# Loading x and the first two weight units in smaller pieces, and summing the squares of x later

## The chip, the core and the metric

The kernel runs on one core of a Trainium2 chip. The metric is the device time of one execution in microseconds (us), taken as the median of repeated runs. The engines are TensorE (PE in the profile; PEld is its weight load), VectorE (DVE), ScalarE (ACT), GpSimd (POOL, almost unused here) and SyncE (SP), which issues nearly all DMAs. Engines run their own programs in order and wait for each other on semaphores.

## What is computed

Two transformer-like blocks over 256 tokens of width 1024, all in fp32. Only the start of the first block matters here:

```python
h = rmsnorm(x, norm_mix[l])
(fq, fk, fv, ff, gq, gk, gv, gb, ga, gz, sq, sk, sv, gates) = split_projection(h @ w_in[l])
...
qkv = jax.nn.silu(causal_dwconv(jnp.concatenate([gq, gk, gv], axis=-1), gdn_conv[l]))
```

with

```python
y = xf * lax.rsqrt(jnp.mean(xf * xf, axis=-1, keepdims=True) + EPS)
return (y * g.astype(jnp.float32)).astype(x.dtype)
```

After that come attention branches, a gated delta rule, cross attention, an FFN, a second mixer and a mixture of 64 experts whose weights are streamed from memory.

## The kernel before

**Dense units.** Every dense product is cut into weight units of 128 x 2048 words (1 MB), named in the list UNITS in the order in which TensorE takes them: gq0, gq1, gk0, gk1, gv0, gv1, gz0, gz1, fq0, fq1 and so on. SP loads a unit into a slot of `raw` (five slots). ScalarE rounds it to a high part (`w_high`, three slots), VectorE subtracts to get the low part (`w_low`), and TensorE multiplies three times for each of 8 chunks of the width and 2 halves of the outputs: high by high (L359), weight high by input low (L360), weight low by input high (L361). So a unit is 48 matmuls of 128 x 256, a chunk of a unit is 6.

**The first four units.** gq0, gq1, gk0 and gk1 do not wait for the norm: their input is `m_gained`, x times the gain, again as a high part (ScalarE, L1141) and a low part (VectorE, L1670). The factor 1/rms is multiplied in afterwards by `conv_scaled` on VectorE (L1706). gq0 and gq1 are split in pieces: WEIGHT_PIECES says that gq0 is rounded in 4 quarters (`first_high`, L1136, and `first_low`, L1700) and gq1 in 2 halves, and TensorE's `unit_in_pieces` waits for each piece and for each chunk of x. While it waits for the first loads, TensorE runs 84 matmuls on zeros (L454).

**The norm.** ScalarE squares x in four steps (`squares`, L1099). TensorE sums the squares in `group_sums` (L426, 8 matmuls, 16 in the trace), ScalarE copies that out (`keep_sums`, L1086), TensorE finishes in `total` (L433, one matmul, two in the trace), ScalarE takes the root (`mean_root`, L1092), VectorE inverts it (`inverse_root`, L1632). Before the change `group_sums` stands ahead of chunk 4 of gq1 and `total` ahead of chunk 6.

**VectorE's order after that** is fixed by its program: the reciprocal, `conv_scaled` of gq0, the low parts of gk1 and gv0 (L1687), the normalised input `h` (L1654) with its low part (L1651), `conv_scaled` of gq1, the low part of gv1, the convolution of gq (L1736), `conv_scaled` of gk0 and gk1, the low part of gz0, and the convolutions of gk and gv with the low parts of gz1, fq0 and fq1 between them. Units from gv0 on take `h` as input.

**SP's order at the start**: half of x, half of gq0, the other half of x, the other half of gq0, then gq1, the first constants (372 KB), gk0, gk1, gv0, more constants. From unit 5 on a load waits until the unit five places ahead is done. ScalarE's queue loads the small constants with the gains (164 KB), without which x cannot be scaled.

**The experts.** In the second half of the time each expert's weights (6 MB) are loaded into one of four slots, and a load waits until TensorE has finished with the expert in that slot.

Of the kernel before, what the change touches and what calls it, by code (L numbers as in the profile page):

```python
# [82 lines left out]
def program(nc, c1_in, c2_in, sm_in, rb_in, x_in, mem_in, dense_in, rows_w_in, router_w_in, final_w_in, experts_in, out):  # L83
    with ExitStack() as ctx:
        sems = {}

        def sem(name):
            if name not in sems:
                sems[name] = ctx.enter_context(nc.semaphore(name))
            return sems[name]  # L90
# [207 lines left out]
        def place(name):  # L298

            return (ORDER[name] - LAST - 1) % RAW  # L300
# [4 lines left out]

        WEIGHT_PIECES = {UNITS[0]: 4, UNITS[1]: 2}

# [41 lines left out]
        def _(pe):  # L349
# [70 lines left out]
            def group_sums(name, sq=sq):  # L420

                ps = aux.fill(pe, f"ms_{name}")
                for k in range(DC):
                    pe.wait_ge(sem("squares"), quarter(name, k // 2))
                    g = 32 * (k % 4)
                    ins = mm(ps[g:g + 32, 0:T], C("ones", n=32), sq[:, k, :], start=(k < 4), stop=(k >= 4))  # L426
                ins.then_inc(sem("group_sums"), 1)
# [44 lines left out]
            pe.wait_ge(sem("consts_loaded"), 16)  # L472
            unit_in_pieces("gq1", {4: lambda: group_sums("mix"), 6: lambda: total("mix")})
            unit("gk0", m_gained); unit("gk1", m_gained)
            unit("gv0", HI, split_input("mix"), by_chunk=True); unit("gv1")
# [580 lines left out]
        def _(act):  # L1056
# [73 lines left out]
            warmed[0] += 1  # L1130
            act.wait_ge(sem("small_loaded"), 16)

# [4 lines left out]
            for q in range(4):  # L1137
                if q % 2 == 0:
                    act.wait_ge(sem(f"x_loaded{q // 2}"), 16)
                for k in range(2 * q, 2 * q + 2):  # L1140
                    ac(m_gained[0][:, k, :], x[:, k, :], ACT.Copy, scale=S_("norm_mix", k)).then_inc(sem("gained_high"), 1)  # L1141
                if q % 2 == 0:
                    act.wait_ge(sem("first_half_loaded") if q == 0 else loaded(UNITS[0])[0], 16)
                first_high(UNITS[0], q)
            act.wait_ge(*loaded(UNITS[1]))
            first_high(UNITS[1], 0)
            squares("mix", x, lambda q: (sem(f"x_loaded{q // 2}"), 16))
            first_high(UNITS[1], 1)
            w_next[0] = 2
# [466 lines left out]
        def _(dve):  # L1616
# [75 lines left out]
            V.memset(warm_out[0:1, :], 1.0).then_inc(sem("warm_ready"), 1)  # L1692
            dve.wait_ge(sem("small_loaded"), 16)

# [15 lines left out]
            for q in range(4):  # L1710
                if q % 2 == 0:
                    dve.wait_ge(sem(f"x_loaded{q // 2}"), 16)
                for k in range(2 * q, 2 * q + 2):
                    gained_low("mix", x, "norm_mix", m_gained, k)
                first_low(UNITS[0], q)
            first_low(UNITS[1], 0); first_low(UNITS[1], 1)
            w_next[0] = 2
# [682 lines left out]
        def _(sp):  # L2400
            for hf in range(2):
                c = slice(hf * DC // 2, (hf + 1) * DC // 2)
                sp.dma_start(x[:, c, :], x_in[:, c, :]).then_inc(sem(f"x_loaded{hf}"), 16)
                c = slice(hf * UNIT // 2, (hf + 1) * UNIT // 2)
                sp.dma_start(raw[:, place(UNITS[0]), c], dense_in[0][:, c]).then_inc(
                    sem("first_half_loaded") if hf == 0 else loaded(UNITS[0])[0], 16)
            def load_part(e, at, n, dst, landed):
# [13 lines left out]
            for n, name in enumerate(UNITS):  # L2421
# [7 lines left out]
                if n >= RAW:  # L2429
                    sp.wait_ge(*done[UNITS[n - RAW]])  # L2430
                if n == 0:
                    continue
# [273 lines left out]
```

## Time and profile before

| what | us |
|---|---|
| median of 3 runs | 1598.35 (1597.69 to 1598.38) |
| the profiled execution, its own time | 1596.86 |
| its span, first to last instruction | 1595.1 |
| TensorE busy | 1285.8 (81%) |
| VectorE busy | 611.3 (38%) |
| ScalarE busy | 473.4 (30%) |
| mean granted TensorE clock | 0.926 |

Positions below are us from the start of the span. "Busy" is time in which an engine executes; a matmul's row shows a duration that overlaps with its neighbours, so starts are compared. A bracket at the end of a row gives the idle time ahead of that instruction and what ended it. The granted clock is a share of 2.4 GHz.

### The profile page before, as it was taken

Reading aid. Unit: us, or ns where it says so; the run is one execution under the profiler, and the core shown is the slowest. Engines: PE = TensorE matmul, PEld = TensorE weight load, DVE = VectorE, ACT = ScalarE, POOL = GpSimd, SP = SyncE. Lnnn points to the kernel's source line nnn. Section 1 sums busy time; section 2 is a strip of 40 time slices with the busy share of each in tenths; the row PEclk is TensorE's granted clock in tenths of the full one; section 3 lists DMA queues with packets and bytes.
Section 4 is the critical chain, followed back from the end, with each engine's and each line's share of the span. In section 5 each row is a group of like instructions: output and inputs, shape, how many; then the busy total and the mean of one; then the engine's idle time right before and its main releaser. Section 6 shows DMA issues by size and latency. Waiting matters only on the chain.

```text
span 1595.1 us, 31991 instructions
## 1 busy us (share of the span) xinstructions
PE 1285.8 (81%) x14098; PEld 1006.6 (63%) x14098; DVE 611.3 (38%) x986; ACT 473.4 (30%) x767; POOL 0.2 (0%) x4
## 2 busy tenths in 40 slices
PE   9999999999999999998676576575675666656656
PEld 9999999999999999985333343342342333333333
DVE  6967657777977777831100010010110110110101
ACT  6855575466644465421000000000000000000001
POOL 0000000000000000000000000000000000000000
PEclk9999999999999999999988898798798897888888
DMA  8442234444566656899999999999999999999997
GB/s 338 159 151 101 94 133 158 168 177 171 179 240 239 252 182 212 309 351 425 439 434 431 433 433 434 431 431 433 434 429 433 434 434 434 434 434 434 433 428 314
DMA packets 31099, 518.94 MB, mean 325 GB/s; under 512 B 3632, under 2 KB 3760, under 8 KB 6576
## 3 DMA queue, kind: packets, MB, share of 16 engines
q1 hardware_dynamic: 30240, 516.64, 78.9%
q10 hardware_dynamic: 784, 1.22, 0.3%
q8 instruction: 57, 0.93, 0.2%
q14 instruction: 18, 0.15, 0.0%
HBM read 515.75 MB, written 1.05 MB: 324 GB/s over the span
## 4 chain that ended last, share of the span: by engine, by line
PE 53%; DMA 39%; DVE 5%; ACT 2%; issue 1%; SPq 0%; DVEq 0%; ACTq 0%
DMA e_all<-experts 39%; PE psum L359 11%; PE psum L360 11%; PE psum L361 11%; PE psum L988 7%; PE psum L1033 4%; PE psum L1041 2%; DVE w_low L1687 1%; PE psum L595 1%; PE psum L1018 1%; ACT x_actT L1600 1%; DVE x_yb L2375 1%; DVE a_gdn_qk L1736 1%; DMA w_raw<-dense 1%; PE psum L964 0%
## 5 line engine op out<-in xcount | busy, mean ns | idle before, releaser
L988 PE MATMUL psum<-e_all,x_xt 128*32 128x256 f32 x4096 | 292.9, 449 | 219.6 <-DMA e_all<-experts 219.6
L988 PEld LDWEIGHTS psum<-e_all,x_xt 128*32 128x32 f32 x4096 | 144.0, 128 | 358.1 <-DMA e_all<-experts 234.7
L359 PE MATMUL psum<-h_high,w_high 128*128 128x256 f32 x864 | 245.9, 285 | 1.0 <-DVE w_low L1687 1.0
L360 PE MATMUL psum<-h_low,w_high 128*128 128x256 f32 x864 | 242.7, 281 | 0.0
L361 PE MATMUL psum<-h_high,w_low 128*128 128x256 f32 x864 | 242.6, 281 | 0.0
L1687 DVE TENSOR_TENSOR w_low<-w_raw,w_high 128x2048 fp32r<-128x2048 f32 x99 | 226.0, 2289 | 29.3 <-ACT w_high L1124 21.9
L1124 ACT ACTIVATE w_high<-w_raw 128x2048 fp32r<-128x2048 f32 x99 | 189.2, 1914 | 62.2 <-PE psum L361 50.1
L2375 DVE COPY x_yb<-psum 128x256 f32<-128x256 f32 x64 | 27.2, 425 | 423.5 <-PE psum L1033 423.5
L359 PEld LDWEIGHTS psum<-h_high,w_high 128*128 128x128 f32 x864 | 162.7, 188 | 8.1 <-issue 3.8
L360 PEld LDWEIGHTS psum<-h_low,w_high 128*128 128x128 f32 x864 | 162.8, 188 | 0.1
L361 PEld LDWEIGHTS psum<-h_high,w_low 128*128 128x128 f32 x864 | 162.8, 188 | 0.0
L1033 PE MATMUL psum<-e_all,x_actT 128*32 128x256 f32 x2048 | 124.0, 382 | 29.6 <-ACT x_actT L1600 29.6
L2373 DVE TENSOR_TENSOR x_act<-x_sil,psum 128x128 f32<-128x128 f32 x64 | 18.2, 285 | 325.7 <-ACT x_sil L1596 325.7
L1596 ACT ACTIVATE x_sil<-psum 128x128 f32<-128x128 f32 x64 | 17.9, 279 | 417.0 <-PE psum L988 417.0
L1598 ACT ACTIVATE x_scat<-psum 128x256 f32<-128x256 f32 x64 | 24.5, 383 | 297.2 <-PE psum L1018 295.4
L1033 PEld LDWEIGHTS psum<-e_all,x_actT 128*32 128x32 f32 x2048 | 60.4, 109 | 76.0 <-ACT x_actT L1600 33.6
L1041 PE MATMUL psum<-x_yb,x_scat 32*128 32x256 f32 x1024 | 73.3, 400 | 35.0 <-DVE x_yb L2375 35.0
L1041 PEld LDWEIGHTS psum<-x_yb,x_scat 32*128 32x128 f32 x1024 | 46.2, 184 | 67.2 <-DVE x_yb L2375 65.8
L964 PEld LDWEIGHTS psum<-x_s,x_htok 128*128 128x128 f32 x512 | 58.5, 192 | 6.0 <-issue 5.8
L964 PE MATMUL psum<-x_s,x_htok 128*128 128x128 f32 x512 | 61.9, 279 | 0.0
L359 PE MATMUL psum<-act_high,w_high 128*128 128x256 f32 x176 | 49.4, 281 | 0.0
L360 PE MATMUL psum<-act_low,w_high 128*128 128x256 f32 x176 | 49.4, 281 | 0.0
(462 smaller groups left out, 1904.2 us busy)
## 6 DMA issues: line engine op xcount, KB each, us to landing
e_all<-experts SPq DMA_DIRECT2D x54, 6144.0 KB, 44.9
w_raw<-dense SPq DMA_DIRECT2D x100, 1024.0 KB, 4.8
e_all<-experts SPq DMA_DIRECT2D x11, 2048.0 KB, 24.3
e_all<-experts SPq DMA_DIRECT2D x17, 1024.0 KB, 7.8
e_all<-experts SPq DMA_DIRECT2D x3, 4096.0 KB, 22.8
e_all<-experts SPq DMA_DIRECT2D x2, 1536.0 KB, 8.3
e_all<-experts SPq DMA_DIRECT2D x1, 2560.0 KB, 9.4
all_c_late<-c SPq DMA_DIRECT2D x1, 2048.0 KB, 19.5
```

The costliest lines, as they stand in the source:

```text
L359: mm(ps, w[0], src[0], start=start, stop=False, **kw)
L360: mm(ps, w[0], src[1], start=False, stop=False, **kw)
L361: return mm(ps, w[1], src[0], start=False, stop=stop, **kw)
L964: last = mm(psum[:, bank, i * P:(i + 1) * P], X["htok"][:, t, c * P:(c + 1) * P], X["s"][:, t, :], start=(t == 0), stop=(t == TT - 1))
L988: last = mm(half(psum[32 * s:32 * s + 32, GU_BANK[j % 2], 0:256], P), X["xt"][:, k, CAP * j:CAP * (j + 1)], expert_gu(j, k)[:, :, s * P:(s ...
L1033: last = mm(psum[32 * s:32 * s + 32, 7, 0:256], X["actT"][:, CAP * c:CAP * (c + 1)], expert_dn[j][:, c, s * T:(s + 1) * T], start=(c == 0) ...
L1041: last = mm(psum[:, s, t * T:(t + 1) * T], X["scat"][32 * s:32 * s + 32, t * P:(t + 1) * P], X["yb"][32 * s:32 * s + 32, :], start=False, ...
L1124: ac(high(w), raw[:, place(w), :], ACT.Copy).then_inc(sem("w_high"), 1)
L1598: ac(X["scat"], psum[:, 7, 256:512], ACT.Copy).then_inc(sem("scatter_kept"), 1)
L1687: V.tensor_tensor(low(w), raw[:, place(w), :], high(w).bitcast(F32), ALU.subtract).then_inc(sem("w_low"), 1)
L2373: V.tensor_tensor(X["act"], X["sil"], psum[:, GU_BANK[j % 2], P:2 * P], ALU.mult).then_inc(sem("e_act"), 1)
L2375: V.tensor_copy(X["yb"], psum[:, 7, 0:256]).then_inc(sem("e_y"), 1)
```

## The change

SP loads x and gq0 as two quarters each, then the second halves of both, then gq1 as two halves. A quarter of x and a quarter of gq0 share a semaphore (`start_loaded0`, `start_loaded1`), the second half of x has `x_half_loaded`, the first half of gq1 `second_half_loaded`. ScalarE rounds a quarter of gq0 ahead of the two chunks of x of that quarter, not after them, and VectorE follows in the same order. gq1 is rounded in four quarters. The squares of x come after all four. `group_sums` stands ahead of chunk 7 of gq1, `total` in gk0 between its two halves. Two waits of VectorE (small constants, x) go, since ScalarE's results imply them.

```diff
--- before.py
+++ after.py
@@ -303,7 +303,7 @@
             n = place(name)
             return sem(f"unit_loaded{n}"), 16 * (1 + len([u for u in UNITS[:ORDER[name]] if place(u) == n]))
 
-        WEIGHT_PIECES = {UNITS[0]: 4, UNITS[1]: 2}
+        WEIGHT_PIECES = {UNITS[0]: 4, UNITS[1]: 4}
 
         def pieces(n):
 
@@ -470,8 +470,8 @@
                 done[name] = proj.full(name)
             unit_in_pieces("gq0", {})
             pe.wait_ge(sem("consts_loaded"), 16)
-            unit_in_pieces("gq1", {4: lambda: group_sums("mix"), 6: lambda: total("mix")})
-            unit("gk0", m_gained); unit("gk1", m_gained)
+            unit_in_pieces("gq1", {7: lambda: group_sums("mix")})
+            unit("gk0", m_gained, between=lambda: total("mix")); unit("gk1", m_gained)
             unit("gv0", HI, split_input("mix"), by_chunk=True); unit("gv1")
 
             pe.wait_ge(sem("late_consts_loaded"), 48)
@@ -1128,24 +1128,29 @@
             act.wait_ge(sem("warm_ready"), 2)
             ac(warm_out[0:1, 0:1], warm_out[0:1, 15:16], ACT.Sqrt)
             warmed[0] += 1
-            act.wait_ge(sem("small_loaded"), 16)
 
             def first_high(name, q):
 
                 n = UNIT // WEIGHT_PIECES[name]
                 ac(high(name)[:, q * n:(q + 1) * n], raw[:, place(name), q * n:(q + 1) * n], ACT.Copy).then_inc(sem("w_high"), 1)
             for q in range(4):
-                if q % 2 == 0:
-                    act.wait_ge(sem(f"x_loaded{q // 2}"), 16)
+                if q < 2:
+                    act.wait_ge(sem(f"start_loaded{q}"), 32)
+                else:
+                    act.wait_ge(sem("x_half_loaded"), 16)
+                    act.wait_ge(loaded(UNITS[0])[0], 16)
+                first_high(UNITS[0], q)
+                if q == 0:
+                    act.wait_ge(sem("small_loaded"), 16)
                 for k in range(2 * q, 2 * q + 2):
                     ac(m_gained[0][:, k, :], x[:, k, :], ACT.Copy, scale=S_("norm_mix", k)).then_inc(sem("gained_high"), 1)
-                if q % 2 == 0:
-                    act.wait_ge(sem("first_half_loaded") if q == 0 else loaded(UNITS[0])[0], 16)
-                first_high(UNITS[0], q)
+            act.wait_ge(sem("second_half_loaded"), 16)
+            first_high(UNITS[1], 0)
+            first_high(UNITS[1], 1)
             act.wait_ge(*loaded(UNITS[1]))
-            first_high(UNITS[1], 0)
-            squares("mix", x, lambda q: (sem(f"x_loaded{q // 2}"), 16))
-            first_high(UNITS[1], 1)
+            first_high(UNITS[1], 2)
+            first_high(UNITS[1], 3)
+            squares("mix", x, lambda q: (sem("x_half_loaded"), 16))
             w_next[0] = 2
             ahead(UNITS[0], 2)
             keep_sums("mix")
@@ -1690,7 +1695,6 @@
 
             V.memset(warm_zero, 0.0).then_inc(sem("warm_ready"), 1)
             V.memset(warm_out[0:1, :], 1.0).then_inc(sem("warm_ready"), 1)
-            dve.wait_ge(sem("small_loaded"), 16)
 
             def first_low(name, q):
 
@@ -1708,12 +1712,11 @@
                 proj.release(dve, f"{nm}{u}")
                 dve.sem_inc(sem("up_scaled"), 1)
             for q in range(4):
-                if q % 2 == 0:
-                    dve.wait_ge(sem(f"x_loaded{q // 2}"), 16)
+                first_low(UNITS[0], q)
                 for k in range(2 * q, 2 * q + 2):
                     gained_low("mix", x, "norm_mix", m_gained, k)
-                first_low(UNITS[0], q)
-            first_low(UNITS[1], 0); first_low(UNITS[1], 1)
+            for q in range(4):
+                first_low(UNITS[1], q)
             w_next[0] = 2
             lows("gk0")
             normalise("mix", x, A["h"], "norm_mix", H_PARTS, meanwhile="gv0", between=lambda: conv_scaled("gq", 0))
@@ -2398,12 +2401,17 @@
 
         @block.sync
         def _(sp):
-            for hf in range(2):
-                c = slice(hf * DC // 2, (hf + 1) * DC // 2)
-                sp.dma_start(x[:, c, :], x_in[:, c, :]).then_inc(sem(f"x_loaded{hf}"), 16)
-                c = slice(hf * UNIT // 2, (hf + 1) * UNIT // 2)
-                sp.dma_start(raw[:, place(UNITS[0]), c], dense_in[0][:, c]).then_inc(
-                    sem("first_half_loaded") if hf == 0 else loaded(UNITS[0])[0], 16)
+            def load_words(u, lo, hi, landed):
+
+                sp.dma_start(raw[:, place(UNITS[u]), lo:hi], dense_in[u][:, lo:hi]).then_inc(landed, 16)
+            for q in range(2):
+                c = slice(q * DC // 4, (q + 1) * DC // 4)
+                sp.dma_start(x[:, c, :], x_in[:, c, :]).then_inc(sem(f"start_loaded{q}"), 16)
+                load_words(0, q * UNIT // 4, (q + 1) * UNIT // 4, sem(f"start_loaded{q}"))
+            sp.dma_start(x[:, DC // 2:DC, :], x_in[:, DC // 2:DC, :]).then_inc(sem("x_half_loaded"), 16)
+            load_words(0, UNIT // 2, UNIT, loaded(UNITS[0])[0])
+            load_words(1, 0, UNIT // 2, sem("second_half_loaded"))
+            load_words(1, UNIT // 2, UNIT, loaded(UNITS[1])[0])
             def load_part(e, at, n, dst, landed):
 
                 sp.dma_start(dst, experts_in[bass.ds(e, 1), :, at:at + n].rearrange("a p w -> p (a w)")
@@ -2428,7 +2436,7 @@
                     load_early(2, 2000, 4048)
                 if n >= RAW:
                     sp.wait_ge(*done[UNITS[n - RAW]])
-                if n == 0:
+                if n < 2:
                     continue
                 if n == 2:
                     sp.dma_start(c1, c1_in[:, 0:C1_EARLY]).then_inc(sem("consts_loaded"), 16)
```

On ScalarE, from the second quarter of gq0 to the rounding of gk0, the order before (`w_high<-w_raw` is a piece of a weight unit, `m_gained_high` a chunk of x times the gain, `all_sq` the squares; `unit_loaded4` is gq0 and `unit_loaded0` gq1):

```order
L1136 ACTIVATE w_high<-w_raw 128x512
L1141 ACTIVATE m_gained_high<-all_x,all_sm 128x256 [waits x_loaded1]
L1141 ACTIVATE m_gained_high<-all_x,all_sm 128x256
L1136 ACTIVATE w_high<-w_raw 128x512 [waits unit_loaded4]
L1141 ACTIVATE m_gained_high<-all_x,all_sm 128x256 x2
L1136 ACTIVATE w_high<-w_raw 128x512
L1136 ACTIVATE w_high<-w_raw 128x1024 [waits unit_loaded0]
L1099 ACTIVATE all_sq<-all_x 128x512 [waits x_loaded0] x2
L1099 ACTIVATE all_sq<-all_x 128x512 [waits x_loaded1] x2
L1136 ACTIVATE w_high<-w_raw 128x1024
L1124 ACTIVATE w_high<-w_raw 128x2048 [waits unit_loaded1]
```

And now, from the third quarter of gq0:

```order
L1135 ACTIVATE w_high<-w_raw 128x512 [waits unit_loaded4,x_half_loaded]
L1146 ACTIVATE m_gained_high<-all_x,all_sm 128x256 x2
L1135 ACTIVATE w_high<-w_raw 128x512 [waits unit_loaded4,x_half_loaded]
L1146 ACTIVATE m_gained_high<-all_x,all_sm 128x256 x2
L1135 ACTIVATE w_high<-w_raw 128x512 [waits second_half_loaded]
L1135 ACTIVATE w_high<-w_raw 128x512
L1135 ACTIVATE w_high<-w_raw 128x512 [waits unit_loaded0]
L1135 ACTIVATE w_high<-w_raw 128x512
L1099 ACTIVATE all_sq<-all_x 128x512 [waits x_half_loaded] x4
L1124 ACTIVATE w_high<-w_raw 128x2048 [waits unit_loaded1]
```

Chunks 4 and 5 of x moved from ahead of the wait for the second half of gq0 to behind it, and the squares from between the halves of gq1 to behind all of it.

On TensorE, around the two sums, the order before (24 rows of gq1 stand ahead of the first, 12 between the two, the 12 of chunks 6 and 7 and then gk0 behind):

```order
L426 MATMUL psum<-all_sq,all_c_58 32x256 [waits squares] x8
L359 MATMUL psum<-m_gained_high,w_high 128x256 [waits gained_low,w_low]
L360 MATMUL psum<-m_gained_low,w_high 128x256
L361 MATMUL psum<-m_gained_high,w_low 128x256
...
L433 MATMUL psum<-all_sq,all_c_58 128x256 [waits group_sums_kept]
```

And now (42 rows of gq1 ahead of the first, then chunk 7, the wait for gk0's low part and 24 rows of gk0, then the second):

```order
L426 MATMUL psum<-all_sq,all_c_58 32x256 [waits squares] x8
L359 MATMUL psum<-m_gained_high,w_high 128x256 [waits gained_low]
...
L359 MATMUL psum<-m_gained_high,w_high 128x256 [waits w_low]
L360 MATMUL psum<-m_gained_low,w_high 128x256
L361 MATMUL psum<-m_gained_high,w_low 128x256
...
L433 MATMUL psum<-all_sq,all_c_58 128x256 [waits group_sums_kept]
```

The total moved past chunks 6 and 7 of gq1 and half of gk0, 36 matmuls in all.

## Rows read from the trace of the kernel before

**Rows 1.** The page, part 4: shares of the chain that ended last.

```profile
PE 53%; DMA 39%; DVE 5%; ACT 2%; issue 1%; SPq 0%; DVEq 0%; ACTq 0%
```

**Rows 2.** The chain that ended last, 20.7 to 61: start, us, what.

```profile
20.63 0.12 PE psum L361
20.74 0.45 PE psum L433 x2
...
21.91 1.76 DVE all_sq L1632
...
24.63 2.29 DVE w_low L1687
...
58.29 2.30 DVE w_low L1687
...
60.64 0.39 PE psum L359
```

**Rows 3.** A window: busy PE, PEld, DVE, ACT, POOL; PEclk, DMA share, GB/s.

```profile
21.90:60.60 38.70, 38.22 (x310) 36.84 (x309) 36.73 (x55) 27.34 (x35) 0.00 (x0) 1.00 0.60 226
```

**Rows 4.** TensorE in order of time: start, us, instruction, idle before it.

```profile
1.02 6.38 PE L454 MATMUL psum<-warm_zero 128*128 128x128 bf16 x84 [1.02 <-DVE warm_out L1692]
8.28 0.39 PE L359 MATMUL psum<-m_gained_high,w_high 128*128 128x256 f32 x1 [0.88 <-DVE w_low L1700]
...
11.56 0.39 PE L359 MATMUL psum<-m_gained_high,w_high 128*128 128x256 f32 x1 [0.17 <-DVE w_low L1700]
...
15.06 0.36 PE L359 MATMUL psum<-m_gained_high,w_high 128*128 128x256 f32 x1 [0.41 <-issue]
...
60.64 0.39 PE L359 MATMUL psum<-h_high,w_high 128*128 128x256 f32 x1 [0.52 <-DVE w_low L1687]
```

**Rows 5.** ScalarE and VectorE in order of time, 5 to 21 us.

```profile
5.76 0.91 ACT L1141 ACTIVATE m_gained_high<-all_x,all_sm 128x256 fp32r<-128x256 f32 x2 [3.07 <-DMA all_sm<-small]
...
10.15 0.63 ACT L1136 ACTIVATE w_high<-w_raw 128x512 fp32r<-128x512 f32 x1 [0.32 <-DMA w_raw<-dense]
10.81 0.69 DVE L1700 TENSOR_TENSOR w_low<-w_raw,w_high 128x512 fp32r<-128x512 f32 x1 [0.40 <-ACT w_high L1136]
11.42 0.88 DVE L1670 SCALAR_TENSOR_TENSOR m_gained_low<-all_x,all_sm,m_gained_high 128x256 fp32r<-128x256 f32 x2
...
12.64 1.06 ACT L1136 ACTIVATE w_high<-w_raw 128x1024 fp32r<-128x1024 f32 x1 [0.54 <-DMA w_raw<-dense]
13.61 2.17 ACT L1099 ACTIVATE all_sq<-all_x 128x512 f32<-128x512 f32 x4
...
16.66 1.92 ACT L1124 ACTIVATE w_high<-w_raw 128x2048 fp32r<-128x2048 f32 x1
18.61 2.29 DVE L1687 TENSOR_TENSOR w_low<-w_raw,w_high 128x2048 fp32r<-128x2048 f32 x1 [0.62 <-ACT w_high L1124]
```

**Rows 6.** SP's first issues in order of time: start, us, line.

```profile
0.74 0.40 SPq L2403 DMA_DIRECT2D all_x<-x_t  x1
1.20 0.41 SPq L2405 DMA_DIRECT2D w_raw<-dense  x1
...
2.13 0.63 SPq L2405 DMA_DIRECT2D w_raw<-dense  x1
...
3.46 0.61 SPq L2434 DMA_DIRECT2D all_c<-c  x1
```

**Rows 7.** Lines L2403 (x), then L2405 (gq0): issue to landing of two halves each.

```profile
DMA to landing us min/median/max: 4.8/6.0/7.2
...
DMA to landing us min/median/max: 5.6/6.8/8.0
```

**Rows 8.** The page, part 6: first constants, KB, us from issue to landing.

```profile
all_c<-c SPq DMA_DIRECT2D x1, 372.0 KB, 10.1
```

**Rows 9.** TensorE among the experts: one expert's first product after different waits.

```profile
783.74 3.66 PE L988 MATMUL psum<-e_all,x_xt 128*32 128x256 f32 x64 [0.35 <-DMA e_all<-experts]
...
827.34 5.08 PE L988 MATMUL psum<-e_all,x_xt 128*32 128x256 f32 x64 [5.13 <-DMA e_all<-experts]
```

## The prediction

> **What bounds the kernel now.** I read the page's chain first. It ends in two long stretches, the dense products on TensorE and then the loads of the experts [rows 1]. The loads of dense weights and of experts wait for buffers that TensorE's progress frees, so a shift of TensorE around 60 us, where the loads already wait for it, should arrive at the end whole: nothing behind that point starts by a clock of its own. The question is what sets the time at which TensorE gets there.
>
> The chain in order of time answers it [rows 2]. At 20.74 it is on TensorE with the total of the squares (L433). From there it goes over ScalarE's root to VectorE's reciprocal at 21.91, and then stays on VectorE almost unbroken until the low part of fq0 at 58.29, behind which TensorE starts fq0 at 60.64. The waits agree: TensorE stood idle for 0.52 us ahead of fq0 and the releaser is that low part [rows 4]. Over the window from the reciprocal to fq0 VectorE is busy 36.73 of 38.70 us; the 1.97 left over are small gaps at its own chained steps and one wait for a rounding on ScalarE that itself waited for VectorE's `h` [rows 3]. TensorE is busy 38.22 in that window and looks like the bound, but it is VectorE that ends last. So the start of the reciprocal fixes fq0: 60.64 - 21.91 = 38.73 us later. And the reciprocal follows the total: 21.91 - 20.74 = 1.17 us later. What the change does to the moment of the total is what it does to the time.
>
> **The start of TensorE.** Before, the first product waits for x, the gains, a quarter of gq0 and its two roundings and starts at 8.28 [rows 4]. The change puts a quarter of x and a quarter of gq0 first. The first two issues brought 512 KB each and landed at 0.74 + 4.8 = 5.54 and 1.20 + 5.6 = 6.80 [rows 6, 7]; two quarters are the bytes of the first, so I take about 5.5 for both. ScalarE then rounds the weight (0.63) and scales x, which still waits for the gains at 5.76 [rows 5]. That would let TensorE begin near 7.3. But its 84 matmuls on zeros run until 1.02 + 6.38 = 7.40 [rows 4] and stand ahead in its order, so the start is 7.45 whatever lands earlier. The gain here is 8.28 - 7.45 = 0.83 us, and it cannot be more. The second quarter lands with the bytes that had landed at 6.80, in time. Chunks 0 to 3 are 24 matmuls at 0.12 [rows 2], 2.9 us, so TensorE is through with them at about 10.4.
>
> **The wait for the second halves.** Chunk 4 needs the second half of gq0. The bytes ahead of it are the same as before, so I keep its landing at 2.13 + 8.0 = 10.13 [rows 6, 7]. Before, ScalarE and VectorE had chunks 4 and 5 of x ready by then, and only the weight's two roundings were left: 10.15 to 10.81 to 11.50, TensorE at 11.56 [rows 4, 5]. Now the chunks of x come behind the weight. After 10.15 + 0.63 + 0.03 VectorE starts the low weight at 10.81, the low part of chunk 4 starts 0.61 later (10.81 to 11.42 in the same order before) and takes about 0.48, half of the pair's 0.88 with their overlap [rows 5]. TensorE starts chunk 4 at 11.96, 0.4 later than before, after some 1.5 us of idling. The 0.83 of the start is gone. Bounds: if the half landed so early that TensorE never waited, chunk 4 would start at 10.4. If it took its old 8.0 us from its new place, the sixth issue, which stood at 3.46 [rows 6], it would land at 11.46, and chunk 4 would start at 13.3. I stay at 10.13, since several loads were outstanding by 2.13 and the queue had bytes to move.
>
> **From chunk 4 to the total.** Before, from gq1's start at 15.06 to the total at 20.74 are 5.68 us [rows 2, 4]; 36 matmuls at 0.12 are 4.32, so the group sums with the restart behind them cost 1.36. Now there stand between chunk 4 and the total 24 matmuls of gq0, 48 of gq1, the group sums and 24 of gk0: 96 x 0.12 + 1.36 = 12.9 us. The total starts at 11.96 + 12.9 = 24.8, against 20.74: **4.1 us later**.
>
> **Is anything else late?** ScalarE from 10.15: two quarters of gq0 with their chunks, each 0.53 + 0.80 by the spacing of rows [rows 5], until 12.8; four pieces of gq1, which had landed by 12.64, until 15.0; squares 2.17, until 17.1; the rounding of gk0 1.92, until 19.0. The group sums are reached at 11.96 + 66 x 0.12 = 19.9, so the later squares are covered by 2.8 us of products. gk0's low part takes 2.29 from 19.0 to 21.3 and TensorE reaches gk0 at 22.0: covered by 0.7. The two extra pieces of gq1 on each engine cost about 0.1 and lie in the same cover, and the cut of gq1 removes the 0.41 that TensorE idled at 15.06. The first constants are awaited ahead of gq1, which starts at 14.8. They landed at 3.46 + 10.1 = 13.6 [rows 6, 8]; behind the same bytes they cost nothing, and if the later issue delayed them by its full 1.6 us they would add 0.4. Waits taken off VectorE cost nothing: what they waited for is implied in ScalarE's results, and VectorE idles there.
>
> **Behind the total** VectorE, through with gk0 at 21.3, stands idle for 4.7 us until the reciprocal at 26.0. Everything of its order queues behind that: gk1's low part ends 24.63 + 2.29 - 21.91 = 5.0 us after the reciprocal's start [rows 2], at 31.0. TensorE is through with gk0 at 24.8 + 0.45 + 2.9 = 28.2 and waits 2.8 us for it. Before, gk1 began at 28.4, 1.5 us behind its low part; now right behind it, so TensorE has 1.5 us more to wait later, spread over gz0 and fq0, 2.0 with the 0.52. fq0 starts at 60.64 + 4.1 = 64.7. A lower clock after the new idle time would be paid out of these 2.0: an expert's product took 5.08 after 5.13 us of waiting against 3.66 after 0.35 [rows 9], a loss of 1.4.
>
> A rule speaks against cutting loads. The four halves of x and gq0 landed within 10.13 - 0.74 = 9.4 us [rows 6, 7], so what each load costs beside its bytes overlapped at least in part. The Trainium skill, "DMA: Bandwidth & Descriptors", section "Anatomy of one DMA", gives a fixed 2.0 us to every load beside its bytes (fitted on another issuing path), and its section "Bandwidth" asks for loads of 1 MB or more. If the two loads that now stand ahead paid it in series, chunk 4 and the end would come 4 us later still, 8 in all, as an estimate from that page; in series the four halves could not have landed so early. The rival on later landings below goes by rows alone.
>
> **The sum.** -0.83 at the start, +1.2 at chunk 4 (together +0.4), -0.6 for the gap ahead of gq1 (15.06 less 11.56 + 24 x 0.12), and +4.3 for the 36 matmuls that the total moved past: +4.1. The profiled execution took 1596.86, its span 1595.1; it would become 1600.9. The median shown is 1.49 above that execution, so I forecast 1598.35 + 4.1 = **1602.4**. About 0.2% (3.2 us) is what a measurement of this kernel can tell from no change.
>
> **Rivals.**
> (a) *The second halves land in time.* With fewer large loads queued behind, the half of gq0 lands up to 1.5 us earlier. Each 0.1 earlier moves the total 0.1 forward; at 9.2 the shift is 3.2, and without any wait +2.5: 1600.9 to 1601.5, within 0.2%. For it: gq1, whose bytes competed, is now issued later. Against: bytes ahead are the same.
> (b) *The smaller loads land later*, up to 11.46: +4.9 to +5.4, 1603.2 to 1603.8. For it: two more issues ahead. Against: the queue was full.
> (c) *TensorE, not VectorE, sets fq0*: not slower. If VectorE could make up its late start, fq0 would come when TensorE arrives. TensorE reaches gk0 at 22.0 where it was at 20.74 + 0.45 + 1.4 = 22.6 with the total already done: 0.2 ahead, and without the 0.52 wait 0.7: 1597.6 to 1598.4. It decides only if VectorE loses 4 us of work between reciprocal and fq0; the window shows 1.97 idle, in its own chain [rows 3].
> (d) *The early start carries to the end*: at most the 0.83, never over 0.2%.
>
> **How the numbers follow.** The forecast with shifts of 3.2 to 4.9: 0.58. (a) 0.21, (b) 0.12, (c) 0.07, (d) 0.01, and 0.01 for what I overlook on the fast side. Slower by over 0.2%: 0.58 + 0.12 = 0.70. Within 0.2%: 0.21 + 0.07 + 0.01 = 0.29. Faster: 0.01. The range takes the bounds of the landing, +2.5 to +5.4, with the 0.4 of the constants and the scatter of the runs: 1600.4 to 1604.2.
>
> **What would show it.** In the profile after: the first product at 7.45, chunk 4 near 12.0 after 1.5 us of idling, the total near 24.8, VectorE idle for over 4 us ahead of the reciprocal, TensorE idle for nearly 3 us ahead of gk1 with gk1's low part as releaser, fq0 near 64.7 with the same 38.7 us behind the reciprocal, and the experts' stretch as before. The forecast is wrong if the second half of gq0 lands far from 10.1, or if fq0 comes less than 38 us after the reciprocal.

## The result and the profile after

The changed kernel takes 1602.37 us (median of 8 runs, 1600.88 to 1604.32) against 1597.75 of the kernel before on the same chip (8 runs, 1596.57 to 1598.38). The ratio is 1.003, with a 95% interval of 1.0021 to 1.0039: 4.62 us slower. The forecast was 4.1 slower.

The profiled execution of the changed kernel took 1604.32 us, its span 1602.5, and it is the longest of its 8 runs; the profiled execution of before, with 1596.86, is a further run, and only two of the 8 were shorter. So positions are compared below, and sizes are taken from medians.

Part 4 of the page, the chain that ended last, gives TensorE (PE) two points more than before and VectorE (DVE) two points less [rows 1]; two points are about 32 us:

```profile
PE 55%; DMA 39%; DVE 3%; ACT 2%; issue 1%; SPq 0%; DVEq 0%; ACTq 0%
```

The chain of the changed kernel in order of time, over the stretch that answers to [rows 2] (start, length, what; all in us):

```profile
26.31 0.45 PE psum L433 x2
...
26.84 0.48 ACT all_sq L1092
...
27.46 1.76 DVE all_sq L1637
29.25 0.70 DVE a_fox_q L1710
...
30.18 2.30 DVE w_low L1692
32.49 0.04 issue
32.53 0.39 PE psum L359
```

The total (L433), the root on ScalarE, the reciprocal, `conv_scaled` and gk1's low part follow each other as before, but the total is at 26.31 where it was at 20.74. New is the last line: behind gk1's low part the chain goes over to TensorE, which had waited for it, and stays on TensorE up to fq0, where before it stayed on VectorE. That is the difference in the shares. The timelines below show that the two engines now reach fq0 almost together.

TensorE's timeline, which answers to [rows 4] (start, duration, instruction, and in the bracket the idle time ahead and its releaser):

```profile
1.02 7.21 PE L454 MATMUL psum<-warm_zero 128*128 128x128 bf16 x84 [1.02 <-DVE warm_out L1697]
8.04 0.36 PE L359 MATMUL psum<-m_gained_high,w_high 128*128 128x256 f32 x1
...
10.79 0.36 PE L359 MATMUL psum<-m_gained_high,w_high 128*128 128x256 f32 x1 [1.09 <-DVE m_gained_low L1675]
...
13.53 0.36 PE L359 MATMUL psum<-m_gained_high,w_high 128*128 128x256 f32 x1 [1.08 <-DVE m_gained_low L1675]
...
26.15 0.59 PE L433 MATMUL psum<-all_sq,all_c 128*128 128x256 f32 x2
...
32.53 0.39 PE L359 MATMUL psum<-m_gained_high,w_high 128*128 128x256 f32 x1 [2.95 <-DVE w_low L1692]
...
65.89 0.28 PE L361 MATMUL psum<-h_high,w_low 128*128 128x256 f32 x1
66.18 0.39 PE L359 MATMUL psum<-h_high,w_high 128*128 128x256 f32 x1
```

The rows in order: the zeros, the first product, chunks 2 and 4 of gq0 (each after a wait), the total, gk1, the last product ahead of fq0, and fq0. TensorE starts 0.24 earlier than before (8.04 against 8.28) and reaches chunk 4 about 2 us later (13.53 against 11.56). The total starts 5.57 later (26.15 against 20.58 in the timeline, where the first of its two matmuls stands a little ahead of its place in the chain), and fq0 5.54 later (66.18 against 60.64).

VectorE's timeline of the changed kernel (the low part of gk0, the reciprocal, the low part of fq0) shows the new wait: gk0's low part ends at 22.67, and then VectorE has nothing to do for 4.79 us.

```profile
20.38 2.29 DVE L1692 TENSOR_TENSOR w_low<-w_raw,w_high 128x2048 fp32r<-128x2048 f32 x1 [2.80 <-ACT w_high L1124]
27.46 1.75 DVE L1637 RECIPROCAL all_sq<-all_sq 128x256 f32<-128x256 f32 x1 [4.79 <-ACTq L1094]
...
63.84 2.29 DVE L1692 TENSOR_TENSOR w_low<-w_raw,w_high 128x2048 fp32r<-128x2048 f32 x1
```

From the reciprocal to fq0 it is 66.18 - 27.46 = 38.72 us, against 38.73 before. The kernel did not lose time in that stretch; it entered it late.

fq0's low part ends at 63.84 + 2.29 = 66.13, and fq0 starts 0.05 behind that, as it did before (58.29 + 2.29 and 60.64). TensorE's last product ahead of it started at 65.89, so at the usual spacing of 0.12 fq0 could have started at 66.01. VectorE is still the last at fq0, but only by 0.17 us, and neither a bracket nor the chain shows so little.

What the loads did is seen on ScalarE, in the roundings of gq0's first and second quarter and of its second half, each released by its load:

```profile
5.20 0.63 ACT L1135 ACTIVATE w_high<-w_raw 128x512 fp32r<-128x512 f32 x1 [2.52 <-DMA w_raw<-dense]
...
8.90 0.63 ACT L1135 ACTIVATE w_high<-w_raw 128x512 fp32r<-128x512 f32 x1 [2.27 <-DMA w_raw<-dense]
...
11.63 0.63 ACT L1135 ACTIVATE w_high<-w_raw 128x512 fp32r<-128x512 f32 x1 [1.30 <-DMA w_raw<-dense]
```

The first quarter is there 1.6 us before the half that it replaces (6.80 [rows 6, 7]), the second quarter 2.1 us after it, and the second half 1.5 us later than the 10.13 of before.

### The profile page after: what moved, and what is told of

The parts are those of the page before. It is cut to its first block, busy times and chain, and to the rows that moved or that the text cites. A ratio compares the mean times of both kernels' runs of the same rounds, so it can differ in the third digit from the quotient of the medians.

```text
span 1602.5 us, 31999 instructions
## 1 busy us (share of the span) xinstructions
PE 1287.9 (80%) x14098; PEld 1008.8 (63%) x14098; DVE 611.0 (38%) x988; ACT 473.4 (30%) x769; POOL 0.2 (0%) x4
## 4 chain that ended last, share of the span: by engine, by line
PE 55%; DMA 39%; DVE 3%; ACT 2%; issue 1%; SPq 0%; DVEq 0%; ACTq 0%
DMA e_all<-experts 38%; PE psum L359 12%; PE psum L360 11%; PE psum L361 11%; PE psum L988 7%; PE psum L1033 4%; PE psum L1041 2%; PE psum L595 1%; PE psum L1018 1%; ACT x_actT L1605 1%; DVE x_yb L2378 1%; DVE w_low L1692 1%; DMA w_raw<-dense 1%; PE psum L964 0%; PE psum L564 0%
```

## The experiments

The theory is the forecast's: VectorE's queue behind the reciprocal is a fixed 38.7 us long and sets fq0, so the moment of the total is the whole effect, and it is the place of the sums that moves the total. The first rival is that the loads in smaller pieces are to blame. The second is that TensorE itself sets fq0, so that VectorE's late start would not matter, or not for its full length.

The kernels in one view, positions from each one's profiled execution and times as medians. The difference is to the kernel before on the same chip (1597.68 of 24 runs beside e1 to e4, 1597.69 of 23 runs beside e5 to e8).

| kernel | median us (runs) | ratio [95%] | difference us | total | reciprocal | fq0 | reciprocal to fq0 |
|---|---|---|---|---|---|---|---|
| before | 1597.75 (8) | | | 20.58 | 21.91 | 60.64 | 38.73 |
| after | 1602.37 (8) | 1.003 [1.0021, 1.0039] | +4.62 | 26.15 | 27.46 | 66.18 | 38.72 |
| e1, total ahead of gk0 | 1599.84 (11) | 1.0013 [1.0004, 1.0022] | +2.16 | 24.17 | 25.48 | 64.21 | 38.73 |
| e2, sums moved alone | 1602.41 (7) | 1.003 [1.0019, 1.0041] | +4.73 | 24.83 | 26.14 | 64.86 | 38.72 |
| e3, loads changed alone | 1598.95 (11) | 1.0007 [0.9998, 1.0016] | +1.27 | 20.82 | 22.13 | 60.85 | 38.72 |
| e4, halves in place of quarters | 1602.23 (6) | 1.0031 [1.0019, 1.0043] | +4.55 | 24.62 | 25.93 | 64.65 | 38.72 |
| e5, gk1's low part ahead | 1599.97 (11) | 1.0015 [1.0006, 1.0024] | +2.28 | 24.54 | 25.86 | 62.39 | 36.53 |
| e6, total behind gk0 | 1604.73 (5) | 1.0046 [1.0032, 1.0059] | +7.04 | 27.65 | 28.96 | 68.20 | 39.24 |
| e7, sums earlier | 1596.62 (11) | 0.9993 [0.9984, 1.0002] | -1.07 | 19.16 | 21.08 | 60.24 | 39.16 |
| e8, the change again | 1602.36 (7) | 1.0028 [1.0016, 1.0039] | +4.67 | 24.78 | 26.09 | 64.80 | 38.71 |

**The sums' place alone (e2).** The kernel before with nothing changed but where TensorE takes the sums:

```diff
-            unit_in_pieces("gq1", {4: lambda: group_sums("mix"), 6: lambda: total("mix")})
-            unit("gk0", m_gained); unit("gk1", m_gained)
+            unit_in_pieces("gq1", {7: lambda: group_sums("mix")})
+            unit("gk0", m_gained, between=lambda: total("mix")); unit("gk1", m_gained)
```

> The kernel before with one step moved: the group sums ahead of chunk 7 of gq1 and the total between the halves of gk0, as changed; loads, pieces and squares as before. Theory V: the total moves past 36 matmuls, from 20.7 to 25.0, fq0 from 60.6 to 64.9, time +4.3 us (+0.27%), with TensorE waiting some 2.9 us ahead of gk1. Rival L: loads are as before, so no change (0 to +0.4).

It is 4.73 us slower than before, as slow as the whole change. TensorE's timeline of e2 shows the total, gk1 and fq0:

```profile
24.83 0.59 PE L433 MATMUL psum<-all_sq,all_c 128*128 128x256 f32 x2
...
31.21 0.39 PE L359 MATMUL psum<-m_gained_high,w_high 128*128 128x256 f32 x1 [2.95 <-DVE w_low L1687]
...
64.86 0.39 PE L359 MATMUL psum<-h_high,w_high 128*128 128x256 f32 x1 [1.10 <-DVE w_low L1687]
```

The loads are those of before, and yet the total is 4.25 later, gk1 waits 2.95 for its low part and fq0 comes 4.22 later, again behind a VectorE row. The place of the sums is enough for the whole loss.

**The loads alone (e3).** The changed kernel with the sums back at chunks 4 and 6 of gq1, and the squares again between its two halves. The loads, the order of the weight ahead of x and the four pieces of gq1 stay as changed:

```diff
-            unit_in_pieces("gq1", {7: lambda: group_sums("mix")})
-            unit("gk0", m_gained, between=lambda: total("mix")); unit("gk1", m_gained)
+            unit_in_pieces("gq1", {4: lambda: group_sums("mix"), 6: lambda: total("mix")})
+            unit("gk0", m_gained); unit("gk1", m_gained)
...
             first_high(UNITS[1], 1)
+            squares("mix", x, lambda q: (sem("x_half_loaded"), 16))
             act.wait_ge(*loaded(UNITS[1]))
             first_high(UNITS[1], 2)
             first_high(UNITS[1], 3)
-            squares("mix", x, lambda q: (sem("x_half_loaded"), 16))
```

> The changed kernel with the sums back in their old places (ahead of chunks 4 and 6 of gq1) and the squares back between the halves of gq1; loads, pieces and the order weight ahead of x stay as changed. Theory V: chunk 4 of gq0 starts near 13.5 as in the changed kernel, 2.0 late, 0.6 of it is given back by the missing gap ahead of gq1: the total starts near 22.1, 1.4 us late, time +1.4 us (+0.09%). Rival L: the whole loss stays, +4.6 us.

It differs by +1.27 us from before, and the interval reaches from just under no change to 1.0016. TensorE's timeline of e3 (chunk 4 of gq0, the total, fq0):

```profile
12.44 0.36 PE L359 MATMUL psum<-m_gained_high,w_high 128*128 128x256 f32 x1 [2.13 <-DVE m_gained_low L1675]
...
20.82 0.59 PE L433 MATMUL psum<-all_sq,all_c 128*128 128x256 f32 x2
...
60.85 0.39 PE L359 MATMUL psum<-h_high,w_high 128*128 128x256 f32 x1 [0.49 <-DVE w_low L1692]
```

Here the start is early and chunk 4 late, as in the changed kernel. The total and fq0 stand 0.24 and 0.21 behind those of before. The second half of gq0 landed at 10.54 in this execution, not near 11.6 as the expectation took it. The rival on which the loads are the whole loss is out: the upper end of the interval is 2.6 us. Whether they cost some tenths is not settled.

**Quarters or halves (e4).** The changed kernel, its sums where the change put them, but x and gq0 loaded as halves:

```diff
-                if q < 2:
-                    act.wait_ge(sem(f"start_loaded{q}"), 32)
-                else:
+                if q == 0:
+                    act.wait_ge(sem("start_loaded0"), 32)
+                elif q > 1:
...
-            for q in range(2):
-                c = slice(q * DC // 4, (q + 1) * DC // 4)
-                sp.dma_start(x[:, c, :], x_in[:, c, :]).then_inc(sem(f"start_loaded{q}"), 16)
-                load_words(0, q * UNIT // 4, (q + 1) * UNIT // 4, sem(f"start_loaded{q}"))
+            sp.dma_start(x[:, 0:DC // 2, :], x_in[:, 0:DC // 2, :]).then_inc(sem("start_loaded0"), 16)
+            load_words(0, 0, UNIT // 2, sem("start_loaded0"))
```

> The changed kernel with x and gq0 loaded in halves again, four loads in place of six ahead of gq1; order of work and places of the sums stay as changed. Theory V with the landing of the second half of gq0 as the price of the smaller loads: the half lands near 10.1 and not 11.6, chunk 4 starts near 12.0 and not 13.5, the total near 24.8 and not 26.3, time 1.5 us under the changed kernel's profile and +4.1 us on the kernel before. The first product starts near 8.7 and that costs nothing. Rival L: the loss is gone, 0 us on the kernel before.

It is 4.55 us slower than before; the quarters neither cost nor gave anything that these medians can tell (4.62 and 4.67 with them). In TensorE's timeline of e4 (first product, chunk 4, total, gk1, fq0) it starts 0.64 later than in the changed kernel and is at chunk 4 sooner:

```profile
8.68 0.36 PE L359 MATMUL psum<-m_gained_high,w_high 128*128 128x256 f32 x1 [0.59 <-DVE m_gained_low L1675]
...
11.99 0.36 PE L359 MATMUL psum<-m_gained_high,w_high 128*128 128x256 f32 x1 [0.23 <-DVE m_gained_low L1675]
...
24.62 0.59 PE L433 MATMUL psum<-all_sq,all_c 128*128 128x256 f32 x2
...
31.00 0.39 PE L359 MATMUL psum<-m_gained_high,w_high 128*128 128x256 f32 x1 [2.96 <-DVE w_low L1692]
...
64.65 0.39 PE L359 MATMUL psum<-h_high,w_high 128*128 128x256 f32 x1 [1.09 <-DVE w_low L1692]
```

**The total half a unit sooner (e1).** The changed kernel with the total ahead of gk0, not inside it:

```diff
-            unit("gk0", m_gained, between=lambda: total("mix")); unit("gk1", m_gained)
+            total("mix")
+            unit("gk0", m_gained); unit("gk1", m_gained)
```

> The changed kernel with one step moved: the total of the squares stands ahead of gk0, not between its halves. Loads, pieces, squares and the group sums stay as changed. Theory V (the time follows the moment of the total, by way of VectorE's reciprocal, 38.7 us ahead of fq0): the total starts 24 matmuls or 2.9 us earlier, near 23.4 instead of 26.3; fq0 near 63.3; time about 2.9 us under the changed kernel, 1.7 us over the kernel before (+0.1%). TensorE's wait of 2.95 us ahead of gk1 shrinks to about 0.1 and the granted clock stays at its upper level there. Rival L (the smaller loads that land later are the whole loss, by way of TensorE's late chunks): no change from the changed kernel, +4.6 us.

It gives back 2.5 of the 4.6 us (24 products at 0.12 are 2.9). Its second half of gq0 landed as late as 12.05 in the profiled execution, so its positions are later than the 23.4 and 63.3 expected, but the distance from the reciprocal (25.48) to fq0 (64.21) is the same 38.73.

**The total half a unit later (e6).** The kernel before with the group sums at chunk 4 of gq1 and the total behind the whole of gk0:

```diff
-            unit_in_pieces("gq1", {4: lambda: group_sums("mix"), 6: lambda: total("mix")})
-            unit("gk0", m_gained); unit("gk1", m_gained)
+            unit_in_pieces("gq1", {4: lambda: group_sums("mix")})
+            unit("gk0", m_gained); total("mix"); unit("gk1", m_gained)
```

> The kernel before with the total alone put off further, behind the whole of gk0; group sums, loads, pieces, squares as before. A doubled dose. Theory V: the total moves past 12 matmuls of gq1 and 48 of gk0, 7.2 us, from 20.7 to 27.9; reciprocal at 29.1, fq0 at 67.8, time +7.2 us (+0.45%). TensorE waits 5.7 us ahead of gk1; the clock falls behind that and costs some 1.5 us of products, paid out of waits at gz0 and fq0. Rival S (a late total costs only what TensorE waits ahead of gk1, 5.7, and the rest is caught up): +5.7.

It is 7.04 us slower than before. The interval, 5.1 to 9.4 us, does not by itself exclude the 5.7 of the other reading; the trace speaks against it. VectorE's timeline of e6, the reciprocal and the low part of fq0:

```profile
28.96 1.75 DVE L1632 RECIPROCAL all_sq<-all_sq 128x256 f32<-128x256 f32 x1 [8.14 <-ACTq L1094]
...
65.32 2.29 DVE L1687 TENSOR_TENSOR w_low<-w_raw,w_high 128x2048 fp32r<-128x2048 f32 x1
```

The reciprocal is 7.05 later than before, and fq0's low part, at 65.32 where it was at 58.29, 7.03 later. But here it is not VectorE that comes last at fq0. TensorE's timeline of e6 (gk1, the last product ahead of fq0, and fq0, found as the 256th matmul behind the first of gk1, as in the changed kernel and in e8) and, below it, a window behind that wait (columns as in [rows 3]):

```profile
34.03 0.58 PE L359 MATMUL psum<-m_gained_high,w_high 128*128 128x256 f32 x1 [5.79 <-DVE w_low L1687]
...
68.08 0.28 PE L361 MATMUL psum<-h_high,w_low 128*128 128x256 f32 x1
68.20 0.28 PE L359 MATMUL psum<-h_high,w_high 128*128 128x256 f32 x1
```

```profile
34.00:38.00 4.00, 3.97 (x18) 3.97 (x19) 4.00 (x6) 0.84 (x2) 0.00 (x0) 0.50 0.01 2
```

The low part of fq0 ends at 65.32 + 2.29 = 67.61. TensorE gets to fq0 only at 68.20 and goes on without a wait, 39.24 behind the reciprocal and 7.56 later than before. After its wait of 5.79 us the granted clock was at the lower of its two levels (0.50), and the first 24 matmuls of gk1 took 5.15 us (its 25th starts at 39.18) where 24 x 0.12 are 2.9: some 2.3 us lost, and the waits that came later did not cover all of it. So with the total inside gk0 fq0 moves with the total (4.0 to 5.6 us in after, e2, e4 and e8), and with the total behind gk0 the lower clock adds about half a microsecond to its 7.07 in the trace. The median, 7.04, is too coarse to tell the two.

**VectorE's queue cut (e5).** If the length of the queue behind the reciprocal sets fq0, then work taken out of it must come back. Here gk1's low part (2.29 us) goes ahead of the reciprocal, into the idle time; ScalarE rounds gk1 earlier for it:

```diff
-            ahead(UNITS[0], 2)
+            ahead(UNITS[0], 3)
             keep_sums("mix")
...
-            lows("gk0")
+            lows("gk1")
             normalise("mix", x, A["h"], "norm_mix", H_PARTS, meanwhile="gv0", between=lambda: conv_scaled("gq", 0))
```

> The changed kernel with one step of VectorE moved: the low part of gk1 comes ahead of the reciprocal, into the 4.8 us in which VectorE stood idle; ScalarE rounds gk1 ahead of its copy of the group sums. The total stays where the change put it (about 26). Theory V in its sharp form (what counts is VectorE's work behind the total, not the total's place as such): reciprocal unmoved, 38.72 - 2.21 = 36.5 us from the reciprocal to fq0, fq0 2.2 us earlier, time +2.4 us on the kernel before; TensorE's wait of 2.95 ahead of gk1 gone, clock at its upper level. Rival T (TensorE sets fq0): the wait ahead of gk1 goes and fq0 comes 2.95 or more earlier. Rival N (VectorE's order is of no account): +4.6.

It is 2.28 us slower than before, so 2.4 of the changed kernel's 4.7 come back. VectorE's timeline of e5, the low parts of gk0 and gk1 and the reciprocal:

```profile
18.76 2.29 DVE L1692 TENSOR_TENSOR w_low<-w_raw,w_high 128x2048 fp32r<-128x2048 f32 x1 [2.80 <-ACT w_high L1124]
21.62 2.29 DVE L1692 TENSOR_TENSOR w_low<-w_raw,w_high 128x2048 fp32r<-128x2048 f32 x1 [0.57 <-ACT w_high L1124]
25.86 1.75 DVE L1637 RECIPROCAL all_sq<-all_sq 128x256 f32<-128x256 f32 x1 [1.94 <-ACTq L1094]
```

and in TensorE's, fq0:

```profile
62.39 0.39 PE L359 MATMUL psum<-h_high,w_high 128*128 128x256 f32 x1 [1.11 <-DVE w_low L1692]
```

The total stands at 24.54, where the change put it; the reciprocal to fq0 is now 36.53, shorter by 2.2. TensorE's late sums are unchanged and VectorE's queue is shorter by 2.29. The rival on which TensorE sets fq0 gave 2.95 or more, since the wait ahead of gk1 is gone as well; instead TensorE waits 1.11 for VectorE's low part ahead of fq0. That refutes it here. It becomes true only in e6, above.

**The sums earlier than before (e7).** The other direction: the kernel before with gq1 in four pieces, the squares after its second, and the sums at chunks 2 and 4:

```diff
-        WEIGHT_PIECES = {UNITS[0]: 4, UNITS[1]: 2}
+        WEIGHT_PIECES = {UNITS[0]: 4, UNITS[1]: 4}
...
-            unit_in_pieces("gq1", {4: lambda: group_sums("mix"), 6: lambda: total("mix")})
+            unit_in_pieces("gq1", {2: lambda: group_sums("mix"), 4: lambda: total("mix")})
...
-            squares("mix", x, lambda q: (sem(f"x_loaded{q // 2}"), 16))
             first_high(UNITS[1], 1)
+            squares("mix", x, lambda q: (sem(f"x_loaded{q // 2}"), 16))
+            first_high(UNITS[1], 2)
+            first_high(UNITS[1], 3)
...
-            first_low(UNITS[1], 0); first_low(UNITS[1], 1)
+            for q in range(4):
+                first_low(UNITS[1], q)
```

> The kernel before with gq1 in four pieces and the sums earlier: group sums ahead of chunk 2 of gq1, total ahead of chunk 4; squares between the halves of gq1; loads as before. A step the other way. Theory V: the total comes near 19.3 instead of 20.7, but VectorE is busy with gk0's low part until 21.1, so the reciprocal starts at 21.1 instead of 21.9, 0.8 earlier; TensorE, 0.6 earlier by the missing gap ahead of gq1, reaches fq0 near 59.5. fq0 at 59.8, time -0.8 us, under what can be told from no change; the trace tells it. Rival L: 0.

It differs by -1.07 us, and the interval holds no change. Its total now waits for ScalarE's copy of the group sums, as the bracket in TensorE's timeline of e7 says (the total, the last product ahead of fq0, and fq0):

```profile
19.16 0.70 PE L433 MATMUL psum<-all_sq,all_c 128*128 128x256 f32 x2 [0.33 <-ACT all_sq L1086]
...
59.94 0.28 PE L361 MATMUL psum<-h_high,w_low 128*128 128x256 f32 x1
60.24 0.39 PE L359 MATMUL psum<-h_high,w_high 128*128 128x256 f32 x1
```

VectorE's timeline of e7, the low part of gk0 and the reciprocal:

```profile
18.87 2.29 DVE L1689 TENSOR_TENSOR w_low<-w_raw,w_high 128x2048 fp32r<-128x2048 f32 x1 [1.03 <-ACT w_high L1124]
21.08 1.74 DVE L1634 RECIPROCAL all_sq<-all_sq 128x256 f32<-128x256 f32 x1
```

The total came 1.42 earlier, but the reciprocal only 0.83: it starts right behind gk0's low part, without an idle time, so VectorE's own work ahead of it is now the limit. fq0 came 0.40 earlier: the stretch between is 39.16. The missing 0.43 lies in one gap ahead of a `conv_scaled` row on VectorE (0.70 idle where the kernel before has 0.24). What makes that gap is open. It hides little, for TensorE's last product ahead of fq0 started at 59.94 and fq0 could not have started before 60.06. There is little more to be had by this road.

**The changed kernel again (e8)**, for the scatter of its positions:

> The changed kernel once more, for a second trace and a time beside the others of this call. Theory V: whatever the second half of gq0 landed at in this execution (between 10.5 and 12.1 in three executions with quarter loads, 10.0 to 10.1 in three with halves), chunk 4 starts 1.8 to 1.9 behind it, the total 12.8 behind chunk 4, fq0 39.9 behind the total; time +4.6 us.

It is 4.67 us slower than before. Its fq0 is 4.16 later than that of before, not 5.54 as in the execution shown first. TensorE's timeline of e8 (chunk 4, total, gk1, fq0):

```profile
12.15 0.36 PE L359 MATMUL psum<-m_gained_high,w_high 128*128 128x256 f32 x1 [1.89 <-DVE m_gained_low L1675]
...
24.78 0.60 PE L433 MATMUL psum<-all_sq,all_c 128*128 128x256 f32 x2
...
31.16 0.54 PE L359 MATMUL psum<-m_gained_high,w_high 128*128 128x256 f32 x1 [2.96 <-DVE w_low L1692]
...
64.80 0.39 PE L359 MATMUL psum<-h_high,w_high 128*128 128x256 f32 x1
```

Here the second half of gq0 landed at 10.26, and these four positions are within 0.2 us of the forecast's (11.96, 24.8, 31.0 and 64.7).

## Why the prediction was right

**The number: in part luck.** 1602.4 was forecast and 1602.37 measured, but two misses cancel in it. The forecast stood on a median of 1598.35 from 3 runs, where 8 runs give 1597.75, and on a shift of 4.1, where 4.62 was measured.

**What bounds the kernel: right.** In before, after, e1 to e4 and e8 the reciprocal and fq0 are 38.71 to 38.73 apart, while the total moves over 5.6 us. e5 shortens the distance by shortening VectorE's queue. Rival (c), on which TensorE sets fq0, does not hold for the change, but narrowly: at fq0 VectorE is the last by 0.17 us in after and by 0.15 in e8. In e6 (39.24) TensorE is the last, and the prediction's rule that the reciprocal fixes fq0 ends there. e7, with 39.16, has the unexplained gap.

**The start of TensorE: a size off, without effect.** It was put at 7.45 and came at 8.04 in the execution shown, since the 84 products on zeros took 7.21 us and not 6.38. Over the ten profiled executions they took 6.11 to 7.21; what makes the difference is open. That zeros and not data hold it was right: the first product has no wait ahead of it.

**The second quarter: wrong.** The step took it to land with the bytes that had landed at 6.80, "in time". It landed at 8.90 in the execution shown, at 9.43 in e1, and by 6.75 in e3, e5 and e8. Where it was late, chunk 2 waited (1.09 in the execution shown) and used up time that TensorE would else have waited ahead of chunk 4.

**The second half of gq0: right on most executions.** The forecast kept 10.13. With quarters it landed at 11.63 (the execution shown), 12.05 (e1), 10.54 (e3), 10.01 (e5) and 10.26 (e8); with halves at 10.09 (e4) and 9.97 (e2). The rival on later landings, (b), named up to 11.46 as its bound. So it happened in two executions of five, up to 0.6 beyond its bound, but not in the median: e4 and the changed kernel end 0.1 us apart. The prediction named a landing far from 10.1 as a sign of being wrong; the execution shown first has that sign, and its fq0 is 5.5 us late, not 4.1. Whether the quarters cost a few tenths on average is open. A series of full prices, which the prediction worked out from the Trainium skill, "DMA: Bandwidth & Descriptors", section "Anatomy of one DMA", as an estimate of 4 us more at chunk 4, is not what any of these executions shows: the latest chunk 4, at 13.95 in e1, is 2.0 us behind the forecast's 11.96.

**From chunk 4 to the total: right.** 12.9 us were summed up; 26.31 - 13.53 = 12.78 were measured. In e8 chunk 4 came at 12.15 (forecast 11.96) and the total, in the chain's count, 12.79 later at 24.94 (24.8).

**What covers the rest: right.** The squares and gk0's low part were in time, and no wait appears between chunk 4 and gk1 that costs time. VectorE idled 4.79 (4.7 forecast), TensorE waited 2.95 ahead of gk1 (2.8 forecast).

**The clock behind that wait: right that it is paid out of later waits.** A window on gk1 in before and in after (columns: stretch and its length, then busy time and count of PE, PEld, DVE, ACT and POOL, the granted clock, DMA share and GB/s). Before:

```profile
33.40:36.80 3.40, 3.40 (x31) 3.40 (x30) 2.85 (x6) 3.27 (x5) 0.00 (x0) 1.00 0.57 171
```

After:

```profile
29.50:32.50 3.00, 0.08 (x1) 0.00 (x0) 2.76 (x3) 1.78 (x1) 0.00 (x0) 1.00 0.89 339
33.40:36.80 3.40, 3.40 (x18) 3.40 (x18) 3.40 (x7) 1.14 (x2) 0.00 (x0) 0.52 0.21 87
```

In the first row of after TensorE is idle, in the second it runs at the lower of its two levels and gets through 18 matmuls where it had done 31: 13 x 0.12 = 1.6 us behind. fq0 nevertheless starts 38.72 behind the reciprocal, and of the 1.1 us that TensorE waits ahead of it in e2 and e4, whose clock stayed up, 0.17 are left in after and 0.15 in e8. The loss was taken from waiting. The prediction counted 2.0 us of waiting as room for it; 1.6 used and 0.17 left make about 1.8. In e6 some 2.3 were lost, and they did not fit.

**The rest of the way: right in the median.** The first long product of the experts starts at 713.91 against 708.25, 5.66 later, with fq0's 5.54 just handed on. In each of the other profiled executions, too, that product has moved as far as fq0 within 0.22 us (4.14 for 4.22 in e2, 7.35 for 7.56 in e6). Of the 7.4 us between the spans of the two profiled executions about 1.7 arise behind that, in the experts' stretch. That stretch scatters: from fq0 to the end of the span it took 1534.5 us in the execution of before, 1533.8 in e6, the slowest kernel, and 1535.0 to 1537.2 in the others, e3 and e7 among them, whose medians lie close to that of before. It is put down to scatter between executions and not to the change; what causes it is open.

## What to carry to other kernels

A reduction's last small product may cost its own engine nothing wherever it stands and still be the release of another engine's whole in-order queue: place it by who waits for it. To price such a move, measure the distance from the release to the next point where the two engines meet; if that distance is all work, the delay arrives whole, as 4.0 to 5.6 us did here. Look as well at what the wait does to the other engine: in e6 its lower clock came on top. In the other direction the gain ends at the next thing that the queue's engine has to do first, as in e7. Loading the first bytes in smaller pieces brought those bytes earlier here (1.6 us) and not the ones behind them, so look first whether the engine waits for the first piece or for the last.

## What was not expected of the hardware

**The clock's fall was not the same each time.** After almost the same wait of TensorE ahead of gk1 (2.95, 2.95, 2.96, 2.96 us) the granted clock was at its lower level in after and e8 and at full in e2 and e4. The same microsecond of gk1 in e2 and, below it, in e8 (columns as above):

```profile
33.00:34.00 1.00, 1.00 (x11) 1.00 (x10) 1.00 (x3) 0.00 (x0) 0.00 (x0) 1.00 0.16 66
```

```profile
33.00:34.00 1.00, 1.00 (x6) 1.00 (x6) 1.00 (x3) 0.00 (x0) 0.00 (x0) 0.50 0.26 107
```

11 matmuls against 6 in one microsecond. In e6, after 5.79 us of waiting, it fell too (0.50 from 34 to 38 us), and in e1 after only 2.25 us of waiting ahead of chunk 2 of gq0 (0.52 from 11.3 to 14.7):

```profile
11.32 0.42 PE L359 MATMUL psum<-m_gained_high,w_high 128*128 128x256 f32 x1 [2.25 <-DVE m_gained_low L1676]
```

In e3, after 2.13 us ahead of chunk 4, the matmuls kept their full spacing of 0.12. No run here shows what decides it after waits of 2 to 3 us.

**The same small load landed at very different times.** The second quarter of gq0, 256 KB, issued at 2.12 behind the same three loads, was there by 6.75 in e3, e5 and e8, at 8.90 in after and at 9.43 in e1. As halves, the four loads of the start kept their places within a few tenths (second half of gq0 9.97 to 10.27 in before, e2, e4, e6 and e7).
